# First stage of an encoder block: a new order of weight units, and products of zeros in front

## The diff under test

Q's first unit is put between the first two A1 units and the third, and Q's second ahead of A1's two-block units, in the loads, the conversions on ScalarE and VectorE, and the products. VectorE first fills half of `squares` with zeros, and TensorE multiplies it with itself eight times into a bank that is not yet in use. V's second unit is loaded and converted ahead of the edge tokens.

```diff
--- before.py
+++ after.py
@@ -86,6 +86,7 @@
 
 
 A1_SINGLE = 4
+ZERO_PRODUCTS = 8
 A1_UNITS = A1_SINGLE + (KT - A1_SINGLE) // 2
 
 
@@ -101,6 +102,8 @@
     units += [(("A1", k), 512, [(0, 512, k)]) for k in range(A1_SINGLE)]
     units += [(("A1", u), 1024, [(i * 512, 512, 2 * u - A1_SINGLE + i) for i in range(2)]) for u in range(A1_SINGLE, A1_UNITS)]
     two_k("Q")
+    units.insert(A1_SINGLE, units.pop(A1_UNITS + 1))
+    units.insert(2, units.pop(A1_UNITS + 1))
     two_k("V")
     two_k("KZ", KZW)
     two_k("R")
@@ -313,6 +316,7 @@
     f_first_in = [sem(f"f_first_in{i}") for i in range(2)]
     f_in, t_in = [sem(f"f_in{i}") for i in range(FEAT_SLOTS)], [sem(f"t_in{i}") for i in range(3)]
     init, gate_w_ok, pad_ok, later_ok = sem("init"), sem("gate_w_ok"), sem("pad_ok"), sem("later_ok")
+    zeros_ok, zeros_mm = sem("zeros_ok"), sem("zeros_mm")
     x_first_ok, f_edge_in, e_hi_ok, e_lo_ok = (sem(n) for n in ("x_first_ok", "f_edge_in", "e_hi_ok", "e_lo_ok"))
     x_hi_ok, x_lo_ok, x_sq, t_hi_ok, t_lo_ok = (sem(n) for n in ("x_hi_ok", "x_lo_ok", "x_sq", "t_hi_ok", "t_lo_ok"))
     eps_ok, to_root_ok, x_v_ok, x_root = sem("eps_ok"), sem("to_root_ok"), sem("x_v_ok"), sem("x_root")
@@ -436,26 +440,27 @@
         load_own_feat(0)
         load_unit(INDEX["A1", 1])
         load_edge_feat(0)
+        load_unit(INDEX["Q", 0])
         load_own_feat(1)
         load_unit(INDEX["A1", 2])
         load_unit(INDEX["A1", 3])
         load_own_feat(2)
+        load_unit(INDEX["Q", 1])
         load_unit(INDEX["A1", 4])
         load_edge_feat(1)
         load_own_feat(3)
         load_unit(INDEX["A1", 5])
-        load_unit(INDEX["Q", 0])
-        load_unit(INDEX["Q", 1])
         load_unit(INDEX["Q", 2])
         load_tok(0)
         load_tok(1)
         load_unit(INDEX["Q", 3])
         sp.dma_start(rot_all, dram["rope"]).then_inc(rope_in, 16)
         load_unit(INDEX["V", 0])
+        load_unit(INDEX["V", 1])
         load_tok(2)
         sp.dma_start(cst[:, 0:HEAD_CST], dram["consts"][:, 0:HEAD_CST]).then_inc(turn_in, 16)
         sp.dma_start(meta_cst, dram["meta_consts"]).then_inc(turn_in, 16)
-        for n in range(INDEX["V", 1], INDEX["V", 3] + 1):
+        for n in range(INDEX["V", 2], INDEX["V", 3] + 1):
             load_unit(n)
         for n in range(INDEX["KZ", 0], INDEX["KZ", 3] + 1):
             load_unit(n)
@@ -662,6 +667,8 @@
             act.wait_ge(t_in[tok_slot(pi)], tok_value(pi))
             if pi:
                 act.wait_ge(x_sq, pi)
+            else:
+                act.wait_ge(zeros_mm, 1)
             if pi >= 2:
                 act.wait_ge(x_v_ok, pi - 1)
             if pi == TILES + 2:
@@ -772,10 +779,11 @@
         act.wait_ge(gain_ok, 1)
         split()
         prep_hi_edge(0)
+        split(until=("Q", 0))
         prep_hi_own(1)
-        split(2)
+        split(until=("A1", A1_SINGLE - 1))
         prep_hi_own(2)
-        split()
+        split(until=("A1", A1_SINGLE))
         prep_hi_edge(1)
         prep_hi_own(3)
         split()
@@ -787,9 +795,8 @@
         for t in range(TILES):
             wait_product(act, a1_mm, 0, t, TILES, ("A1", A1_UNITS - 1))
             act.activation(kv[t][:, :], B[t][:, :], ACT.Copy, scale=r_x[:, t:t + 1]).then_inc(a1_ev, 1)
-        split()
+        split(2)
         prep_squares(TILES)
-        split()
         act.wait_ge(x_root, TILES + 1)
         wait_product(act, a1_mm, 0, TILES, TILES, ("A1", A1_UNITS - 1))
         act.activation(kv_e[0:EDGE, :], B[2][0:EDGE, 0:256], ACT.Copy, scale=r_x[0:EDGE, TILES:TILES + 1]).then_inc(a1_ev, 1)
@@ -1195,6 +1202,7 @@
                 dve.tensor_tensor(rg[t][:, :], rg[t][:, :], mix_gla[t], ALU.mult).then_inc(gate_silu, 1)
 
 
+        dve.memset(squares[:, 0:512], 0.0).then_inc(zeros_ok, 1)
         for i in range(2):
             dve.memset(z_s[i][:, :], 0.0).then_inc(init, 1)
         dve.wait_ge(init, 2)
@@ -1229,9 +1238,9 @@
 
         for t in range(TILES):
             rotated_k(t)
+        split(2)
+        rotated_k(TILES)
         split()
-        rotated_k(TILES)
-        split(2)
         for t in range(TILES):
             dve.wait_ge(q_ev, t + 1)
             rotate(dve, q_rotated, t, q[t], HEADS, rot[t], tmp)
@@ -1736,14 +1745,21 @@
             e.then_inc(kz_mm, 1)
 
 
+        pe.wait_ge(zeros_ok, 1)
+        for _ in range(ZERO_PRODUCTS):
+            e = pe.matmul(ATT[:, :], squares[:, 0:P], squares[:, 0:512], start=True, stop=True)
+        e.then_inc(zeros_mm, 1)
         first_own()
         own("A1", 1, B[0:2], a1_mm, (0, 1))
         own("A1", 0, B[0:2], a1_mm, (2,))
         own("A1", 1, B[0:2], a1_mm, (2,))
+        own("Q", 0, B[3:5], q_mm)
         for u_ in range(2, A1_UNITS):
+            if u_ == A1_SINGLE:
+                own("Q", 1, B[3:5], q_mm)
             own("A1", u_, B[0:2], a1_mm, (0, 1))
             own("A1", u_, B[0:2], a1_mm, (2,))
-        for u_ in range(4):
+        for u_ in range(2, 4):
             own("Q", u_, B[3:5], q_mm)
         pe.wait_ge(a1_ev, TILES)
         own("V", 0, B[0:2], v_mm)
```

## What the kernel has to compute

```python
u = rms_norm(h, mix_norm_g[l])
proj = u @ w_in[l]
q_a, k_a, v_a, q_g, k_g, v_g, r_g, z_g = jnp.split(proj, SPLIT_POINTS, axis=-1)
q_a = rotary(q_a.reshape(B, L, ATT_HEADS, ATT_HEAD_DIM), cos, sin)
k_a = rotary(k_a.reshape(B, L, ATT_KV_HEADS, ATT_HEAD_DIM), cos, sin)
...
h = h + jnp.concatenate([att, o_g], axis=-1) @ w_out[l]
u = rms_norm(h, ffn_norm_g[l])
h = h + (jax.nn.silu(u @ w_ffn_gate[l]) * (u @ w_ffn_up[l])) @ w_ffn_down[l]
```

## Baseline

| what | value |
|---|---|
| median of 3 runs (lowest to highest) | 394.39 us (393.55 to 395.18) |
| the profiled execution's own time | 393.23 us |
| its span, slowest core (all cores) | 391.3 us (390.0 to 391.4) |
| PE busy, DVE busy, ACT busy | 97%, 72%, 66% |
| the chain that ended last: PE, DMA, ACT | 94%, 3%, 1% |
| waits of PE over the whole span, core 1 | 5.2 us before its first product, 0.9 us once for `wh`, 0.2 us once later |
| granted clock of PE, 0 to 40 us, every core | 1.00 |
| core 1, PE, 9.68 to 10.54 us | edge products of the first two units, about 0.12 us apart |
| core 1, VectorE: low part of the first edge half | 8.48 us, 0.49 us long |
| core 0, ScalarE: high part of A1's third unit | 9.05 us, 0.72 us long |
| core 1, DMA, 5 to 9 us; 9 to 12 us | 207 GB/s; 330 GB/s |

### Its profile

One profiled execution on the slowest core, in us unless ns is written; L12 is line 12 of the kernel. 1 busy time (PEld: TensorE's weight loads), 2 busy tenths in 40 slices (PEclk: granted clock), 3 DMA queues, 4 the chain that ended last, 5 costly groups with the idle time before them and its releaser, 6 DMA issues.

```text
span 391.3 us, 7191 instructions; the slowest of 8 cores (390.0 to 391.4 us)
## 1 busy us (share of the span) xinstructions
PE 379.9 (97%) x2729; PEld 350.1 (89%) x2729; DVE 280.4 (72%) x518; ACT 259.6 (66%) x500; POOL 22.3 (6%) x48
## 2 busy tenths in 40 slices
PE   4999999999999999999999999999999999999994
PEld 3788888899999999998789999999999998888883
DVE  3656976589998999999695786757567676543335
ACT  4787869898998899694567876646464657334214
POOL 0011000024401021000000000000000000000000
PEclk9999999999999999999999999999999999999998
DMA  7999950097574762437342686747656485975002
GB/s 191 324 307 290 320 192 2 5 282 267 202 230 152 230 231 87 152 108 227 131 152 86 214 270 183 244 166 215 217 164 204 154 265 202 278 210 192 0 1 109
DMA packets 21747, 72.93 MB, mean 186 GB/s; under 512 B 2416, under 2 KB 3408, under 8 KB 21712
## 3 DMA queue, kind: packets, MB, share of 16 engines
q1 hardware_dynamic: 21424, 72.07, 57.6%
q10 hardware_dynamic: 288, 0.39, 0.3%
HBM read 71.40 MB, written 1.05 MB: 185 GB/s over the span
## 4 chain that ended last, share of the span: by engine, by line
PE 94%; DMA 3%; ACT 1%; DVE 1%; issue 0%; DVEq 0%
PE bank L1939 10%; PE bank L1937 10%; PE bank L1938 10%; PE bank L1985 5%; PE bank L1984 5%; PE bank L1986 5%; PE bank L1512 4%; PE bank L1514 4%; PE bank L1513 4%; PE bank L1552 4%; PE bank L1563 3%; PE bank L1553 3%; PE bank L1712 3%; PE bank L1714 3%; PE bank L1713 3%; DMA raw<-w_in 2%
## 5 line engine op out<-in xcount | busy, mean ns | idle before, releaser
L1028 DVE SCALAR_TENSOR_TENSOR wl<-raw,gains,wh 128x512 fp32r<-128x512 f32 (+1 forms) x127 | 91.9, 779 | 16.4 <-ACT wh L627 16.2
L1937 PE MATMUL bank<-ht_hi,wh 128*128 128x256 f32 x352 | 97.5, 277 | 0.1
L627 ACT ACTIVATE wh<-raw,gains 128x512 fp32r<-128x512 f32 (+1 forms) x127 | 85.3, 740 | 18.0 <-DMA raw<-w_in 6.9
L1938 PE MATMUL bank<-ht_lo,wh 128*128 128x256 f32 x352 | 97.2, 276 | 0.0
L1939 PE MATMUL bank<-ht_hi,wl 128*128 128x256 f32 x352 | 97.2, 276 | 0.0
L1937 PEld LDWEIGHTS bank<-ht_hi,wh 128*128 128x128 f32 x352 | 66.1, 188 | 0.5 <-issue 0.5
L1938 PEld LDWEIGHTS bank<-ht_lo,wh 128*128 128x128 f32 x352 | 66.1, 188 | 0.0
L1939 PEld LDWEIGHTS bank<-ht_hi,wl 128*128 128x128 f32 x352 | 66.1, 188 | 0.0
L1026 DVE TENSOR_TENSOR wl<-raw,wh 128x1024 fp32r<-128x1024 f32 x22 | 26.7, 1224 | 20.8 <-ACT wh L625 20.7
L625 ACT ACTIVATE wh<-raw 128x1024 fp32r<-128x1024 f32 x22 | 23.1, 1059 | 25.5 <-PE bank L1986 16.2
L1512 PE MATMUL bank<-kz_hi,p_hi 128*128 128x272 f32 x120 | 35.9, 299 | 0.2 <-DVE p_lo L1061 0.2
(11 more groups left out here) (253 smaller groups left out, 797.8 us busy)
## 6 DMA issues: line engine op xcount, KB each, us to landing
raw<-w_gu SPq DMA_DIRECT2D x44, 512.0 KB, 5.3
raw<-w_down SPq DMA_DIRECT2D x22, 512.0 KB, 4.6
raw_t<-pre_tok SPq DMA_DIRECT2D x16, 512.0 KB, 5.4
raw_f<-pre_feat SPq DMA_DIRECT2D x15, 512.0 KB, 7.3
raw<-w_in SPq DMA_DIRECT2D x14, 512.0 KB, 8.4
raw<-w_out SPq DMA_DIRECT2D x8, 512.0 KB, 4.5
home<-w_in SPq DMA_DIRECT2D x4, 512.0 KB, 10.7
home<-w_kz SPq DMA_DIRECT2D x4, 272.0 KB, 10.0
```

The costliest lines, as they stand in the source:

```text
L627: e = act.activation(hi[:, o:o + w], src[:, o:o + w], ACT.Copy, scale=g)
L1028: e = dve.scalar_tensor_tensor(out=lo[:, c], in0=src[:, c], scalar=g, in1=hi[:, c].bitcast(F32), op0=ALU.mult, op1=ALU.subtract)
L1937: pe.matmul(out, w_hi, hi, start=k == 0 and m % 2 == 0, stop=False)
L1938: pe.matmul(out, w_hi, lo, start=False, stop=False)
```

## A guess before measuring

TensorE was taken to bound the kernel through its third unit's start. Faster first products against Q's late unit summed to between -1.0 and +0.6 us, likeliest about -0.2: 394.2 us, 8 times in 10 between 392.9 and 395.7.

## Timing with the edit

The kernel needs nearly the same time, 0.29% more.

The changed kernel took 395.95 us as the median of 12 runs, against 394.41 us for 12 runs of the kernel before; the ratio is 1.0029 (95% interval 1.0015 to 1.0043). In five of the twelve runs of the change one or both dies ran at a lower clock (412 us and more); these and three like them of the kernel before (415 us and more) are left out of every ratio, mean and count of cores in this document, and the seven runs of the change that remain have a median of 395.41 us and a mean of 395.2 us. The profiled execution took 396.40 us, its span is 394.5 us on the slowest core, and the other cores have 390.8 to 393.7 us.

The account below looks back on a forecast made before the run.

Parts of the forecast that it names:

- the start of the third unit bounds it: TensorE after its first 12 us: waits for nothing that counts, so moving the third unit's start moves the end equally.
- the zeros speed up what is ahead of it: TensorE's start: zeros take the slow stretch into idle time; first two units end at 9.7 us, not 10.5, core 1.
- the 1.7 us that they were priced at: First ten products at 0.4 us each instead of 0.23: at most 10 x 0.17 = 1.7 us, if data are there.
- the landing of Q's first unit: Third unit's load: lands at 10.69 us like the data it displaces; start 0.6 us later on core 1, 0.1 core 0.
- those two sums: Third unit's start: core 1 at 12.0 instead of 11.46 us; core 0 9.05 + 1.34 = 10.4 against 10.29 us.
- longer rows: Load of Q's first unit: 4 KB rows may bring it somewhat earlier than reckoned; no size given.
- a return to the slow rate in a wait of over 2 us: Wait before Q's unit on slow cores: costs 1.7 us again on top of 0.6, 396.7 us; slower 0.09.
- the later parts: Behind the third unit: nothing later runs dry; V's second unit gets more slack, edge tokens' results less, both off the path.

Follow-up runs that it names:

- the variants: Changed kernel with Q's first unit put back, without zeros, or with six fillers, and kernel before with zeros alone: ratios 0.9998, 1.0009, 0.9994, 0.9988.

## Afterwards

### Why the prediction was wrong

It said 394.2 us (392.9 to 395.7), no change within 0.5% with a chance of 0.82. Measured were 395.95 us (395.41 us as the median of the seven runs that the ratio counts) and a ratio of 1.0029, 1.0015 to 1.0043: within 0.5%, but slower beyond the interval, and the 395.95 us lie outside the range. The change taken once more against the kernel before gave 1.0011 (0.9994 to 1.0028), so the size of the loss is known only roughly; what recurred clearly are the falls of the clock that cause it.

**The main cause.** In the changed kernel TensorE waits 1.5 to 2.8 us for the third unit, now Q's first, on six of eight cores, and in this wait or right behind it the granted clock falls to 0.50 on about one core in five (26 of 136 core spans by their mean granted clock, 0 of 400 in the kernel before). Such a core does its next products 0.43 us apart in the place of 0.23, and ends 1.8 us later than the others (393.53 against 391.76 us, mean of a repeat; 1.6 us in the first runs). The metric takes the slowest of eight cores, and in 10 of 17 runs that was such a core. With six more products of zeros put inside the same wait, 1 of 80 core spans was low and the loss was gone (ratio 0.9994), though the data came as late; with that one unit put back behind A1's fourth, the ratio was 0.9998. What the late unit costs by itself is less settled: it is plain on one core (third unit 2.2 us later, span 393.2 us in the place of 390.0, clock at 1.00), but over all runs with the six products the mean core took 391.53 us against 391.36.

**Right: the start of the third unit bounds it, and the zeros speed up what is ahead of it.** In the profiled executions a core whose clock stays at 1.00 in its first 20 us ends 379.6 to 380.4 us after that start in the kernel before, and 379.4 to 380.7 us after it in the changed one; the five cores whose clock fell have 381.2 to 382.3 us. The forecast had the first two units end at 9.7 us on core 1 in the place of 10.5; they ended at 9.4. But the zeros brought the fast rate from the first product on only five of eight cores, and with the zeros alone, in the old order, the kernel took 393.99 us, ratio 0.9988: of the 1.7 us that they were priced at, waits took back most.

**Wrong: the landing of Q's first unit.** The forecast let its 512 KB land when the 512 KB that it displaces had landed, at 10.7 us on core 1 and 9.05 us on core 0, and so had the third unit start 0.6 us later on core 1 and 0.1 us later on core 0. It was there at 9.57 us on core 1, where the third unit started 0.5 us sooner, and at 11.14 us on core 0, where it started 2.2 us later. The likeliest change of -0.2 us didn't follow from those two sums either: both come out later, and the rest was a guess that longer rows would bring the unit sooner. The kernel waits for the whole unit of 512 KB, and transfers issued behind it delay it: with those held back on all cores it was there at 8.6 to 9.2 us on every core. Whether those of the same core or those of the other seven delay it isn't shown. The Trainium skill (DMA: Bandwidth & Descriptors, section "Queues, rings and completion order") says that a copy is spread over up to 16 rings and that copies needn't complete in the order of their issue. That later transfers delay this one fits it; that one of them was complete ahead of it, no run here shows.

**Wrong: the clock was left out of the sum.** The forecast named a return to the slow rate in a wait of over 2 us as the way to a slower time, and priced it at 1.7 us for ten products, 396.7 us in all; it gave a time over 0.5% slower a chance of 0.09, and its sum holds nothing for it. The mechanism is the one that acted, and the first profiled execution took 396.40 us. On core 3 it held for 14 products and cost 6.12 - 3.2 = 2.9 us, which with the later start of the third unit (12.21 us, 10.93 before) gives 4.2 us; the core was 4.0 us late at the first product with `kz_hi`. It doesn't act on every core, and for a shorter time on most than on core 3, so the mean span of the slowest core is 393.4 us where the kernel before has 392.3 (as measured beside the variants), about 1 us more and not 4. The Trainium skill (TensorE: Matmul & The Clock Gate, section "What's actually happening") says that a gate in front of the array passes half of the clock's pulses after idleness and all of them after activity. The granted clock of 0.50 on core 3 agrees with the half. The idleness here was a wait of 1.8 to 2.5 us on the five cores that fell, while one of 2.79 us left the clock at 1.00.

**Right: the later parts.** Putting V's second unit ahead of the edge tokens, and Q's second unit ahead of A1's two-block units, cost nothing that could be seen: with them in the new order and only Q's first unit put back, the time was that of the kernel before.

### What to carry to other kernels

A wait costs more than its length where the clock can fall in it: look at the windows' granted clock behind each new wait, on every core, not only on the slowest. Making the start fast only pays if the next data are there; otherwise the time won turns into idling, and a few products of zeros inside the wait are then cheaper than the fall (ratio 0.9994 with them, 1.0029 and 1.0011 without). The landing of a large unit put ahead in the stream of loads depends on what is issued behind it, and here it differed by 1.5 us between cores; so give it a range over cores, not the time of the bytes that it displaces.

### What the runs showed of the hardware that was not expected

- In the profiled runs the length of the wait alone doesn't decide the fall: core 0 waited 2.79 us and stayed at 1.00, core 3 fell in a wait of 2.52 us, and in a repeat of the changed kernel three cores fell only when their waits had ended: 0.3 us after one of 2.54 us, 0.7 us after one of 2.04, and 1.3 us after one of 1.77, while a core that waited 2.21 us kept its clock. What decides between them stays open.
- The products of zeros don't always bring the fast rate: in the changed kernel the first real products were still at the slow distance on three of eight cores. On core 6 they ran from 1.18 to 4.8 us, and after a gap of 0.59 us the real products were still 0.43 us apart until about 10 us, while the windows show a granted clock of 1.00. At the very start the products' distance tells more than that column.
- From 5 to 9 us the eight cores together moved about as much in both kernels (the sum of the cores' rates is 1923 GB/s before, 1899 after), but the share of one core changed by up to 75 GB/s (core 2: 209 before, 284 after). Which core gets its early units late is not a trait of the core: core 1 was the first to start the third unit in the first profiled execution of the change (10.96 us) and the last in the second (13.00 us).
